# A kernel with product-key experts: 88 tokens fetch their chosen expert rows, 168 tokens pass through all experts densely

**Profiler page.** The page is one execution under the profiler, slowest core; times in us unless marked ns, Lnnn a source line. Parts: engine busy times, 40 slices in busy tenths (PEclk is TensorE's granted clock), DMA queues, the critical chain, the costliest instruction groups (busy, mean ns, idle before and its releaser), DMA issues. The chain is left out here.

```text
span 4102.9 us, 36789 instructions
## 1 busy us (share of the span) xinstructions
PE 3291.1 (80%) x14330; PEld 2432.7 (59%) x14330; DVE 1831.1 (45%) x3701; ACT 800.9 (20%) x1679; POOL 1249.4 (30%) x1190
## 2 busy tenths in 40 slices
PE   8999975566667999995666665798888889989888
PEld 7888632222223888862222222487787878778787
DVE  2241356666663313136666666362343525334352
ACT  1230121122111122012122211212232100223210
POOL 0000266666663000036666666100121400012140
PEclk9999988778888999998888888899999999999999
DMA  5334599999995334368999999343211034321103
GB/s 194 132 135 144 189 346 353 353 342 351 341 343 201 130 124 143 133 228 331 349 344 346 350 356 353 134 144 112 62 42 52 1 127 134 120 66 42 52 1 108
DMA packets 335402, 800.57 MB, mean 195 GB/s; under 512 B 22874, under 2 KB 134846, under 8 KB 335102
## 3 DMA queue, kind: packets, MB, share of 16 engines
q0 software_dynamic: 147840, 538.25, 35.5%
q1 hardware_dynamic: 187390, 259.97, 19.1%
HBM read 797.09 MB, written 1.05 MB: 195 GB/s over the span
## 5 line engine op out<-in xcount | busy, mean ns | idle before, releaser
L846 PE MATMUL bank<-projections,arena 128*128 128x512 f32 x2048 | 950.7, 627 | 567.3 <-ACT arena L1035 556.5
L846 PEld LDWEIGHTS bank<-projections,arena 128*128 128x128 f32 x2048 | 411.4, 203 | 1105.4 <-issue 1066.4
L1258 DVE SCALAR_TENSOR_TENSOR projections<-projections,normed 128x1024 f32<-128x1024 f32 x512 | 626.9, 1226 | 471.2 <-DMA projections<-peer_u,experts 456.7
L1306 POOL DMA_INDIRECT projections<-peer_v,experts x512 | 513.1, 1002 | 372.0 <-PE bank L846 294.0
L1300 POOL DMA_INDIRECT projections<-peer_u,experts x512 | 534.4, 1044 | 239.4 <-issue 155.4
L1412 PE MATMUL bank<-normed_T,weights 128*128 128x256 f32 x2304 | 523.9, 388 | 0.0
L619 PE MATMUL bank<-normed_T,weights 128*128 128x256 f32 x2304 | 509.4, 380 | 2.5 <-ACT projections L941 2.5
L1412 PEld LDWEIGHTS bank<-normed_T,weights 128*128 128x128 f32 x2304 | 446.9, 196 | 63.8 <-issue 2.0
L619 PEld LDWEIGHTS bank<-normed_T,weights 128*128 128x128 f32 x2304 | 433.5, 190 | 63.0 <-ACT projections L941 3.3
L1035 ACT ACTIVATE arena<-constants_sb,arena 128x128 f32<-128x128 f32 x512 | 195.0, 399 | 589.5 <-PE bank L846 566.0
L1291 POOL DMA_DIRECT2D projections<-peer_sub_keys x2 | 1.7, 840 | 927.7 <-DVE residual L1182 927.7
(11 more groups left out here) (333 smaller groups left out, 3879.9 us busy)
## 6 DMA issues: line engine op xcount, KB each, us to landing
weights<-w_in SPq DMA_DIRECT2D x80, 1024.0 KB, 5.3
weights<-w_in SPq DMA_DIRECT2D x38, 2048.0 KB, 7.8
weights<-w_branch SPq DMA_DIRECT2D x12, 2048.0 KB, 8.2
weights<-w_peer_q SPq DMA_DIRECT2D x8, 2048.0 KB, 8.2
weights<-w_out SPq DMA_DIRECT2D x4, 2048.0 KB, 8.0
projections<-peer_u,experts POOLq DMA_INDIRECT x512, 6.4
weights<-w_ple_gate SPq DMA_DIRECT2D x4, 2048.0 KB, 19.5
projections<-peer_v,experts POOLq DMA_INDIRECT x512, 5.8
```

Of the source, the lines that this page charges most:

```text
L846: m = ten.matmul(banks[c][:], lhsT=k.mem["diag"][:, q % DIAGS, :], rhs=k.v_ring[q % ROWS][:, c * 512:(c + 1) * 512], start=r == 0, stop=r ...
L1258: v.scalar_tensor_tensor(out=u, in0=u, scalar=1.0, in1=k.xn[:, t, :], op0=ALU.mult, op1=ALU.mult, accum_out=mem["dots"][:, b, r:r + 1]).th ...
L1306: pool.indirect_dma_start(k.v_ring[q % ROWS], None, vf, bass.IndirectOffsetOnAxis(ap=experts[:, r:r + 1], axis=0)).then_inc(S.v_loaded[q % ...
```

**Old kernel.**

- Time, median of 3 runs (lowest to highest): 4100.22 us (4099.05 to 4106.28)
- Profiled execution: own time, span: 4104.18 us, 4102.9 us
- Busy: PE, VectorE, ScalarE, GpSimd: 80%, 45%, 20%, 30%
- Moved by DMA over the span: 800.57 MB, mean 195 GB/s
- of that, indirect fetches (software queue): 538.25 MB, 35.5% of 16 engines' span
- of that, other transfers (hardware queue): 259.97 MB, 19.1% of 16 engines' span
- Dots of fetched rows, L1258: 512 of 1226 ns, 626.9 us

**Computes.**

```python
def peer(xn, w_q, sub_keys, u, v):
    xt = xn.reshape(t, d)
    q = (xt @ w_q).astype(jnp.float32).reshape(t, PEER_HEADS, 2, PEER_HALF)
    sc = jnp.einsum('thpc,pnc->thpn', q, sub_keys.astype(jnp.float32))
    top_s, top_i = lax.top_k(sc, PEER_TOPK)
    cand = top_s[:, :, 0, :, None] + top_s[:, :, 1, None, :]
    best_s, best_c = lax.top_k(cand.reshape(t, PEER_HEADS, PEER_TOPK * PEER_TOPK), PEER_TOPK)
    i1 = jnp.take_along_axis(top_i[:, :, 0], best_c // PEER_TOPK, axis=-1)
    i2 = jnp.take_along_axis(top_i[:, :, 1], best_c % PEER_TOPK, axis=-1)
    expert = i1 * N_KEYS + i2
    gate = jax.nn.softmax(best_s, axis=-1)
    ...
        act = jax.nn.gelu(jnp.einsum('cd,chkd->chk', xc, u[ec]))
        return jnp.einsum('chk,chkd->cd', (gc * act).astype(xc.dtype), v[ec])
```

**Modification.** Two ways through the experts.

The first 88 tokens keep the way by fetched rows, in 128 fetches of 88 rows from each table; VectorE now also multiplies and adds the rows of `v`, into two sums. The other 168 tokens go through all 16,384 experts. `u` is laid out on the host as 128 tiles of 512 KB, transposed; the tiles stream through a ring of six, TensorE multiplies each with the 168 tokens, and ScalarE puts the gelu of all activations into one large tile. The chosen row and column numbers and the gates are then turned, and for every token a product of a gated one-hot of the row and a one-hot of the column gives a 128 by 128 table of gates; batches of four tokens fill a PSUM bank, and VectorE multiplies the activations by it. Then the 128 tiles of `v` stream past and TensorE sums. The weights of the gated projection are loaded during that last pass, and the next block's weights wait for its end. Selections and row operations are woven in a fixed order on VectorE.

```diff
-ITEMS, TOPK, ROWS = 16, 16, 8
-DIAGS = 4
...
+ITEMS, TOPK, HEADS = 16, 16, 8
+GATHERED = 88
+DENSE = SEQ - GATHERED
+ROWS, TILES = 4, 6
+SLOTS = HEADS * TOPK
+PAIRS = NKEYS // 2
+BATCH = 4
+BATCHES = DENSE // BATCH
...
+TURN_AT = 60
...
+        self.act = zx[:, 0:NKEYS * DENSE].rearrange("p (i n) -> p i n", n=DENSE)
...
+        self.tile = [ring[:, KD * BLK + s * D:KD * BLK + (s + 1) * D] for s in range(TILES)]
...
+        self.u_ring = [ring[:, rest:rest + D], ring[:, rest + D:rest + 2 * D], ring[:, 0:D], ring[:, D:2 * D]]
+        self.v_ring = [ring[:, 2 * D:3 * D], ring[:, 3 * D:4 * D], tmp_flat[:, 0:D], tmp_flat[:, D:2 * D]]
+        self.added = self.xn[:, 1, :]
...
+        self.hot = [b.rearrange("p (a t n) -> p a t n", a=2, t=BATCH) for b in (self.gain_row, xT_flat[:, 0:D], xT_flat[:, D:2 * D])]
+        self.w_ple = [zx[:, n * KD * BLK:(n + 1) * KD * BLK].rearrange("p (k c) -> p k c", k=KD) for n in range(2)]
...
+def sync_peer(k, l):
...
+    for i in range(2 * NKEYS):
+        if i < TILES:
+            sp.wait_ge(*S.block_done(l, B_PQ + (1 if i < 4 else 2)))
...
+            sp.wait_ge(*S.tile_used(l, i - TILES))
+        src = io["peer_u_tiles"][l, i] if i < NKEYS else io["peer_v"][l, (i - NKEYS) * NKEYS:(i - NKEYS + 1) * NKEYS, :]
+        sp.dma_start(k.tile[i % TILES], src).then_inc(S.tile_loaded[i % TILES].sem, 16)
+        if i == NKEYS + 64:
+            for b in range(2):
+                sp.dma_start(k.w_ple[b], wg[l, :, :, b * BLK:(b + 1) * BLK]).then_inc(S.gate_weights_loaded.sem, 16)
...
 def tensor_peer(k, l):
...
-    ten.wait_ge(*S.scores_copied(l, 7))
-    for it in range(ITEMS):
...
+    for i in range(NKEYS):
+        p, u = divmod(i, 2)
+        bank = ps[4 + p % 4]
+        if u == 0:
+            if p == 0:
+                ten.wait_ge(*S.scores_copied(l, 7))
+            elif p >= 4:
+                ten.wait_ge(*S.pair_ready(l, p - 4))
+            if p == TURN_AT:
+                tensor_turn_picks(k, l)
+        ten.wait_ge(*S.tile_loaded[i % TILES](l, i // TILES))
+        for j in range(KD):
+            m = ten.matmul(bank[:, u * DENSE:(u + 1) * DENSE], lhsT=k.tile[i % TILES][:, j * P:(j + 1) * P], rhs=k.xT[:, j, GATHERED:],
+                           start=j == 0, stop=j == KD - 1)
+        m.then_inc(S.tile_used.sem, 1)
+    for b in range(BATCHES):
+        col, row = k.hot[b % 3][:, 0], k.hot[b % 3][:, 1]
+        bank = ps[4 + b % 4]
+        if b < 4:
+            ten.wait_ge(*S.pair_ready(l, PAIRS - 4 + b))
+        else:
+            ten.wait_ge(*S.pair_gated(l, b - 4))
+        ten.wait_ge(*S.col_hot_ready(l, b))
+        ten.wait_ge(*S.row_hot_ready(l, b))
+        for j in range(BATCH):
+            m = ten.matmul(bank[:, j * P:(j + 1) * P], lhsT=col[:, j, :], rhs=row[:, j, :], start=True, stop=True)
+        m.then_inc(S.spread.sem, 1)
+    ten.wait_ge(*S.picks_copied(l, 1))
+    ten.wait_ge(*S.pair_gated(l, BATCHES - 1))
+    for i in range(NKEYS):
+        n = NKEYS + i
+        ten.wait_ge(*S.tile_loaded[n % TILES](l, n // TILES))
+        for j in range(KD):
+            m = ten.matmul(ps[j // 2][:, (j % 2) * DENSE:(j % 2 + 1) * DENSE], lhsT=k.tile[n % TILES][:, j * P:(j + 1) * P], rhs=k.act[:, i, :],
+                           start=i == 0 and j % 2 == 0, stop=i == NKEYS - 1 and j % 2 == 1)
+            if i == NKEYS - 1 and j % 2 and j < KD - 1:
+                m.then_inc(S.result_done.sem, 1)
+        m.then_inc(S.tile_used.sem, 1)
+    ten.wait_ge(*S.padded(l))
+    for t in range(NT):
+        for q in range(2):
+            ten.wait_ge(*S.result_copied(l, 2 * q + 1))
+            for j in range(4):
+                m = ten.transpose(ps[4 + 2 * t + q][:, j * P:(j + 1) * P], k.xT[:, 4 * q + j, t * P:(t + 1) * P], k.ident)
+            m.then_inc(S.result_turned.sem, 1)
...
+    exps, gelus = 0, 0
+    for p in range(PAIRS):
+        while exps < ITEMS and EXP_AT[exps] <= p:
+            scalar_gate_exp(k, l, exps)
+            exps += 1
+        if gelus < len(GELU_AT) and GELU_AT[gelus] == p:
+            scalar_dots_gelu(k, l, gelus)
+            gelus += 1
+        act.wait_ge(*S.tile_used(l, 2 * p + 1))
+        over = 2 * (p + 1) * DENSE - 1 - k.scores_at
+        if over >= 0:
+            act.wait_ge(*S.selected(l, min(over // 256, ITEMS - 1)))
+        act.activation(k.act[:, 2 * p:2 * p + 2, :], ps[4 + p % 4][:, 0:2 * DENSE].rearrange("p (i n) -> p i n", i=2),
+                       ACT.Gelu_apprx_tanh).then_inc(S.pair_ready.sem, 1)
+        if p == TURN_AT:
...
+    scalar_dots_gelu(k, l, 3)
+    scalar_columns(k, l)
+    for it in range(4, HEADS):
+        scalar_dots_gelu(k, l, it)
+    for b in range(4):
+        if b < 3:
+            act.wait_ge(*S.result_done(l, b))
+        else:
+            act.wait_ge(*S.tile_used(l, 2 * NKEYS - 1))
+        act.activation(k.xT[:, 2 * b:2 * b + 2, GATHERED:], ps[b][:, 0:2 * DENSE].rearrange("p (j n) -> p j n", j=2),
+                       ACT.Copy).then_inc(S.result_copied.sem, 1)
...
+def scalar_columns(k, l):
...
+    for b in range(BATCHES):
+        hot = k.hot[b % 3][:, 0]
+        if b % 2 == 0:
+            act.wait_ge(*S.col_squared(l, b // 2))
+        else:
+            if b >= 3:
+                act.wait_ge(*S.spread(l, b - 3))
+            for j in range(BATCH):
+                n = BATCH * b + j
+                a_ = act.activation(hot[:, j, :], k.const["iota"], ACT.Square, bias=columns[:, n:n + 1])
+            a_.then_inc(S.col_squared_act.sem, 1)
+            act.wait_ge(*S.col_squared_act(l, b // 2))
+        act.activation(hot, hot, ACT.Relu, scale=-2.0, bias=1.0).then_inc(S.col_hot_ready.sem, 1)
...
+def vector_rows(k, l):
...
+    g = slice(0, GATHERED)
+    for it in range(HEADS + 1):
+        if it:
+            v.wait_ge(*S.dots_gelu_ready(l, it - 1))
+            v.wait_ge(*S.gates_ready(l, PLACE[it - 1]))
+            coef = mem["coef"][g, it % 2, :]
+            k.settle_v(v.tensor_tensor(coef, mem["gelu"][g, (it - 1) % 2, :], mem["pick"][g, 0, 2, TOPK * (it - 1):TOPK * it], ALU.mult))
+        for r in range(TOPK):
+            q = it * TOPK + r
+            if it < HEADS:
+                v.wait_ge(*S.u_loaded[q % ROWS](l, q // ROWS))
+                u = k.u_ring[q % ROWS][g, :]
+                v.scalar_tensor_tensor(out=u, in0=u, scalar=1.0, in1=k.xn[g, 0, :], op0=ALU.mult, op1=ALU.mult,
+                                       accum_out=mem["dots"][g, it % 2, r:r + 1]).then_inc(S.dotted.sem, 1)
+                yield
+            if it:
+                q -= TOPK
+                sum_ = k.added[g, :] if q % 2 else k.h[g, 0, :]
+                v.wait_ge(*S.v_loaded[q % ROWS](l, q // ROWS))
+                if q >= 2:
+                    v.wait_ge(*S.v_added(l, q - 2))
+                if q == 1:
+                    v.tensor_scalar(sum_, k.v_ring[1][g, :], coef[:, r:r + 1], None, ALU.mult).then_inc(S.v_added.sem, 1)
+                else:
+                    v.scalar_tensor_tensor(out=sum_, in0=k.v_ring[q % ROWS][g, :], scalar=coef[:, r:r + 1], in1=sum_, op0=ALU.mult,
+                                           op1=ALU.add).then_inc(S.v_added.sem, 1)
+                yield
...
+def vector_gating(k, l):
...
+    turned_ = k.mem["pickT"]
+    v.wait_ge(*S.picks_copied(l, 1))
+    for b in range(BATCHES + 1):
+        if b < BATCHES:
+            if b >= 3:
+                v.wait_ge(*S.spread(l, b - 3))
+            elif b:
+                v.wait_ge(*S.tile_used(l, NKEYS - 1))
+            for j in range(BATCH):
+                n = BATCH * b + j
+                a_ = v.tensor_scalar(k.hot[b % 3][:, 1, j, :], k.const["iota"], turned_[:, 0, n:n + 1], turned_[:, 2, n:n + 1],
+                                     ALU.is_equal, ALU.mult)
+            a_.then_inc(S.row_hot_ready.sem, 1)
+        if b:
+            cs = slice(BATCH * (b - 1), BATCH * b)
+            part = k.act[:, :, cs].rearrange("p i n -> p n i")
+            v.wait_ge(*S.pair_ready(l, PAIRS - 1))
+            v.wait_ge(*S.spread(l, b - 1))
+            v.tensor_tensor(part, part, k.ps[4 + (b - 1) % 4][:].rearrange("p (n i) -> p n i", n=BATCH), ALU.mult).then_inc(S.pair_gated.sem, 1)
+            yield
...
 def vector_peer(k, l):
...
+    rows = vector_rows(k, l)
+    for _ in vector_select(k, l, 0):
+        pass
+    for first, last, n_rows in ((1, 2, 16), (2, 8, 32), (8, 14, 32), (14, 16, 16)):
+        selects = vector_selects(k, l, first, last)
+        n_steps, done = 5 * (last - first), 0
+        for r in range(n_rows):
+            while done * n_rows < r * n_steps:
+                next(selects)
+                done += 1
+            next(rows)
+        for _ in selects:
+            pass
+    vector_gate(k, l, ITEMS - 1)
+    for _ in range(16):
+        next(rows)
+    for b, _ in enumerate(vector_gating(k, l)):
+        if b % 6 == 5:
+            next(rows)
+    for _ in rows:
+        pass
+    v.wait_ge(*S.v_added(l, SLOTS - 1))
```

(182 more changed lines are left out.)

178 lines of the change are left out of this document (68 added, 110 removed).

**After the run.** Change in run time: +12.9%.

The changed kernel took 4630.63 us (median of 4 runs, 4613.57 to 4652.12) against 4099.64 us before (4 runs, 4096.84 to 4106.28): a ratio of 1.1295, with a 95% interval of 1.1246 to 1.1345. It is 531 us slower: in the profiled executions 253 us in the first layer and 268 in the second.

What follows compares the result with a forecast made beforehand. DMA transfers were taken to bound the gather stage; 518 + 320 + 88 + 327 + 8 = 1261 us instead of 1292, 31 us a layer, 62 in all, gave 4040 us, range 3960 to 4130.

Steps and rivals of the forecast that it cites:

- the rate: Gather stage: DMA transfers were taken to move 350 GB/s, for fetched rows and streamed tiles alike.
- The strongest way to the other side: Rows starved beside tiles: each phase 350 us or more, a batch 2.6 us, kernel about 4195 us; slower had chance 0.22.
- The spreading of the gates: Between the passes: 42 batches at 1.8 us, 88 us with the rows between, tile stream standing still.
- PE was sized at half: Tile matmuls: about 150 ns each, 1.2 us of PE a tile, hidden behind 1.5 us of transfer.
- first tile: Start of the first layer's transfers: fetching waits for the last scores, until about 518 us.
- the pass over `u`: First pass: about 310 us of VectorE selections and row operations beside 107 MB of transfers, taken as 320 us.
- the pass over `v`: Second pass: second table with remaining rows and gate weights, 115 MB, 327 us by transfers.
- turning and adding: End of the layer's stage: 8 us.
- the bytes saved: Gather stage transfers: 268 MB a layer before, 226 MB after (92 MB of rows, 134 MB of tiles).
- the stream at rest while gates are spread: Between the two passes: the tile stream stands still during the 88 us of gate batches.
- VectorE's order of selections and row operations: First pass: 15 selections of 10.4 us and 112 row operations of 1.3 us, about 310 us.

**Why the prediction was wrong.**

The forecast was 62 us faster, 4040 us in a range of 3960 to 4130. The kernel became 531 us slower, 4630.63 us.

**The main cause: fetches of 88 rows into SBUF partitions 0 to 87 move slowly, and they slow every transfer beside them.** The step that failed is the rate: the forecast took 350 GB/s, read from fetches of 128 rows, as the rate of any mix of row fetches and tiles. With fetches into partitions 0 to 87 the DMA engines showed no rest (busy share 1.01 to 1.03) and moved 245 to 255 GB/s; a 4 KB packet took 249 to 266 ns, tile or row, where it had taken 176 before. The bytes fell as forecast, from 801 to 718 MB over the whole kernel; the rate fell more. When each fetch brought 128 rows instead, 40 of them unused, packets took 163 to 165 ns, the transfers ran at 391 to 398 GB/s, and the kernel took 4186.3 us: 444 of the 531 us were gone, though as many bytes moved as before the change. The two passes make this up: in the first layer the one over `u` went from 417 to 322 us, the one over `v` from 473 to 352.

**That the place counts, and the second queue does not, is shown by runs.** Fetches of 64 rows into partitions 0 to 63 gave 4383.85 us, the same 64 rows into partitions 32 to 95 gave 4081.83 us, 302 us less, with nothing else different (both leave out what the fetched experts add). Fetches of 96 rows into 0 to 95, a number that divides by the 16 engines, still took 216 to 247 ns a packet and 4522.44 us. Tiles and rows through one queue took 293 ns a packet and 4872.09 us, so the queues' turn-taking is not it. Keeping tiles of `v` back until the rows were done did not help (4730.2 us): alone, 88-row fetches took 294 ns a packet.

The Trainium skill, SBUF — State Buffer, section on the DMA port swizzle, has a rule that would be the reason: each of 16 ports serves 8 partitions, and 0 to 63 lie on only eight of the ports, while 32 to 95 lie on all. By that rule an 88-row fetch puts 8 rows on each of eight ports and at most 4 on any other; the pair of 64-row runs agrees with it. The load by that rule alone does not give the size: 8 rows on the busiest port instead of 5.5 on average would be 1.45 times 176 ns, an estimate of 256 ns, and the rows alone took 294. Nor does it rank the runs: 64 rows into 0 to 63 would be the most uneven, with 8 rows on a port where an even spread has 4, and their packets took 263 to 267 ns, no longer than those of 88 rows.

How much of the loss is the number 88 itself stays open: 96 rows into 0 to 95 took 108 us less than 88 into 0 to 87, and 88 rows spread over other partitions were not timed.

**The strongest way to the other side was put wrongly too.** It was said that rows might get too small a share beside the tile stream, with 4195 us. No queue starved the other: both slowed together (266 ns for rows, 249 for tiles), and the sum of their rates fell.

**The spreading of the gates was sized too small.** The forecast had 1.8 us for a batch of four tokens and 88 us in all, from a 0.67 us multiplication and four small operations, the one-hots. It measured 118 us, and VectorE was busy for 114 of them: the multiplication took 1145 ns instead of 674, its activations lying 672 bytes apart, and each of the four one-hots 427 to 462 ns. Why the multiplication took longer was not tried. The transfers ran at 51 GB/s meanwhile.

**PE was sized at half, which the transfers hid.** The forecast had eight matmuls of 150 ns, 1.2 us a tile, against 1.5 us of transfer, from a row of the trace with eight records in 1.16 us. Those eight records were four matmuls of the program (its loops issue 64 of this kind, the trace has 128 records): each is two records of 145 ns on PE, so a tile takes 2.3 us and a pass 297 us. With rows landing in partitions 32 to 95 PE became what mostly sets both passes: busy 295 of 303 and 299 of 319 us. From this an estimate of the best that the change could give follows: 532 (first tile) + 297 + 117 + 297 + 3 us is 1246 instead of 1292 us, 46 us a layer at most while the gates take 117.

**The sum for the first layer**, forecast and measured: first tile at 518 and 532 us; the pass over `u` 320 and 418; the gates 88 and 120; the pass over `v` 327 and 472; turning and adding 8 and 3; end at 1261 and 1545. Of the 284 us between, 243 are the two passes.

**What was right:** the bytes saved, and the stream at rest while gates are spread. That the first pass took 322 us with 128-row fetches, against 320 forecast, is luck: the forecast had VectorE's order of selections and row operations set it, but with 64-row fetches into partitions 32 to 95 the same order took 303 us, with PE, which was sized at half, busy for 295 of them. What fast transfers leave is little: with 128-row fetches the kernel moves 801 MB as before the change and takes 90 us more. In it the transfers nearly rest for 117 us a layer, and fetching starts 46 us later than before the change; that these two make up the 90 us is argued, not shown.

**What to carry to other kernels.**

A transfer rate belongs to the shape it was read from: before a fetch is cut to fewer partitions, ask which partitions remain, since the wrong set (here 0 to 63 against 32 to 95) slows every other transfer in flight with it. A DMA share near 1 says that engines are occupied, not that they move much (1.03 at 255 GB/s here, 1.01 at 398); look at GB/s beside it, or at the time of one packet, which is what told the two kernels apart here. Count an engine's records in the trace against the program's instructions before pricing a new loop: PE's two records for one matmul doubled the floor of this one.

**What the runs showed of the hardware.**

- Rows of 4 KB into 64 partitions ran beside tiles at 256 GB/s when they were 0 to 63 and at 408 GB/s when they were 32 to 95.
- Two queues at once cost nothing by themselves: 163 to 165 ns a packet in each with 128-row fetches, against 176 ns in the kernel before, whose gather stage ran through one queue.
- Slow row fetches slow the transfers of another queue that go to all 128 partitions: tiles took 165 ns a packet beside 128-row fetches and 249 beside 88-row fetches.
